# A hybrid decoder step: cached pages compressed on GpSimd and VectorE instead of TensorE

**Profiler page.** How to read it: one execution, slowest core, us unless ns; L and a number is a source line. 1 busy time by engine, 2 the same in 40 slices (tenths; PEclk the granted TensorE clock), 3 DMA queues, 4 the chain that set the end, 5 groups by cost and what they waited for, 6 DMA issues and landing times.

```text
span 1426.6 us, 31846 instructions
## 1 busy us (share of the span) xinstructions
PE 1379.0 (97%) x14103; PEld 805.8 (56%) x14103; DVE 339.1 (24%) x762; ACT 155.2 (11%) x419; POOL 69.4 (5%) x121
## 2 busy tenths in 40 slices
PE   9999999999997999999998999999988999999997
PEld 7888788788875568335444335335433335335443
DVE  5122222324459653102110120011110120002111
ACT  3000000001122642000100000000100000000201
POOL 3000000001001531000000000000000000000000
PEclk9999999999997999999999999999999999999999
DMA  9977764465355795899999999999999999999995
GB/s 323 355 290 282 266 237 144 154 233 191 116 164 181 223 296 205 342 386 408 425 407 425 426 424 410 425 405 410 426 407 425 425 425 408 425 385 391 426 425 215
DMA packets 95121, 475.60 MB, mean 333 GB/s; under 512 B 9944, under 2 KB 35720, under 8 KB 70143
## 3 DMA queue, kind: packets, MB, share of 16 engines
q1 hardware_dynamic: 92855, 467.57, 83.0%
q0 software_dynamic: 2128, 5.99, 1.4%
HBM read 469.65 MB, written 12.71 MB: 338 GB/s over the span
## 4 chain that ended last, share of the span: by engine, by line
PE 85%; DMA 11%; DVE 3%; ACT 1%; SPq 0%; issue 0%; DVEq 0%; ACTq 0%
PE banks L1249 32%; PE banks L825 14%; PE banks L1315 14%; PE banks L843 7%; PE banks L915 5%; DMA ring<-in_w_moe_gate 4%; DMA ring<-in_w_moe_up 3%; DMA ring<-in_w_moe_down 2%; PE banks L1176 2%; PE banks L1363 2%; PE banks L806 1%; PE banks L1004 1%; PE banks L1019 1%; PE banks L1035 1%; PE banks L1094 1%; DMA ring<-in_w_pool 1%
## 5 line engine op out<-in xcount | busy, mean ns | idle before, releaser
L1249 PE MATMUL banks<-ring,arena 128*32 128x512 f32 (+1 forms) x5376 | 518.9, 539 | 4.3 <-DMA ring<-in_w_moe_gate 3.2
L1249 PEld LDWEIGHTS banks<-ring,arena 128*32 128x32 f32 x5376 | 182.3, 110 | 317.0 <-issue 307.1
L1315 PE MATMUL banks<-ring,arena 128*32 128x256 f32 x4704 | 261.9, 381 | 16.8 <-DMA ring<-in_w_moe_down 14.4
L1315 PEld LDWEIGHTS banks<-ring,arena 128*32 128x32 f32 x4704 | 150.4, 110 | 121.4 <-DMA ring<-in_w_moe_down 20.6
L825 PE MATMUL banks<-hT,ring 128*128 128x264 f32 x896 | 202.6, 387 | 0.0
L825 PEld LDWEIGHTS banks<-hT,ring 128*128 128x128 f32 x896 | 169.3, 190 | 36.9 <-issue 8.4
L2150 DVE TENSOR_TENSOR xT<-banks,xT 128x264 f32<-128x264 f32 x56 | 24.2, 433 | 455.1 <-PE banks L1363 455.1
L843 PE MATMUL banks<-arena,ring 128*128 128x264 f32 x448 | 101.4, 387 | 0.0
L843 PEld LDWEIGHTS banks<-arena,ring 128*128 128x128 f32 x448 | 84.6, 190 | 19.2 <-issue 5.0
L2164 DVE TENSOR_TENSOR arena<-arena,banks 128x512 f32<-128x512 f32 (+1 forms) x42 | 24.0, 598 | 245.8 <-PE banks L1249 245.8
L915 PE MATMUL banks<-hT,ring 128*128 128x264 f32 x256 | 58.1, 386 | 0.0
(11 more groups left out here) (336 smaller groups left out, 789.9 us busy)
## 6 DMA issues: line engine op xcount, KB each, us to landing
ring<-in_w_moe_gate SPq DMA_DIRECT2D x64, 1792.0 KB, 21.1
ring<-in_w_moe_up SPq DMA_DIRECT2D x64, 1792.0 KB, 19.9
ring<-in_w_moe_down SPq DMA_DIRECT2D x32, 2048.0 KB, 19.5
ring<-in_w_moe_down SPq DMA_DIRECT2D x32, 1536.0 KB, 21.9
arena<-in_cache_kv SPq DMA_DIRECT2D x64, 256.0 KB, 8.0
ring<-in_cache_kv SPq DMA_DIRECT2D x128, 128.0 KB, 2.2
ring<-in_w_ffn_gate SPq DMA_DIRECT2D x7, 2048.0 KB, 14.9
ring<-in_w_ffn_up SPq DMA_DIRECT2D x7, 2048.0 KB, 13.2
```

The source lines that it names most:

```text
L1249: last = mm(banks[CT * q:CT * (q + 1), 2 * t + part, 0:PART_W[part]], xe[:, c, CT * t:CT * (t + 1)], cols.rearrange("p (j s e) -> p s j e" ...
L1315: last = mm(banks[CT * q:CT * (q + 1), 6 + place // 2, 256 * (place % 2):256 * (place % 2 + 1)], mh[:, t, at:at + CT], w[:, r, 256 * h:256 ...
```

**Old kernel.**

| what | value |
|---|---|
| median of 3 runs | 1429.48 us (1428.27 to 1432.72) |
| span of the profiled execution | 1426.6 us |
| TensorE busy, mean granted clock | 1379.0 us, 0.991 |
| VectorE, ScalarE, GpSimd busy | 339.1, 155.2, 69.4 us |
| dense layer, about | 26 to 345 us |

**Computes.**

```python
def compress(x, w_cmp):
    B, L = x.shape[:2]
    nc = L // CMP_BLOCK                     # CMP_BLOCK = 32
    xb = x[:, :nc * CMP_BLOCK].reshape(B, nc, CMP_BLOCK, N_KV_HEADS, HEAD_DIM)
    return jnp.einsum('bnckd,ck->bnkd', xb, w_cmp)

kc = compress(full[:, :, 0], w_cmp_k)       # full = cached pages, then the new token
vc = compress(full[:, :, 1], w_cmp_v)
```

**Patch.** The products are replaced by three steps on other engines. GpSimd multiplies the pages in place by their weights, half of a page half (2 pages, 128x1024) at a time. VectorE turns that in blocks of 32x32, in place, which brings the 32 positions of a block into a row, and sums rows of 32 into `cmp_sums` (32 numbers a partition). These run on VectorE behind units 0 and 2 of an up half and between the adds of blocks 1 to 4 of a down half. The turned layout is then undone by 32 ScalarE copies of 32 partitions in the place of the 16 of 64, and TensorE's 8 transposes go. SyncE waits for sums (two for each page half) instead of products. TensorE's wait for the ScalarE copies moves from ahead of the natural rows to ahead of the decode scores.

```diff
 # SyncE, load of page half m
                     if m >= 3:
-                        sp.wait_ge(comp_ps, m - 2)
+                        sp.wait_ge(comp_summed, 2 * (m - 2))
 # GpSimd, behind its DMA of new_pool_sample, ahead of add_squares(1, NC - 1)
+            gp.wait_ge(wcmp_in, 10 * 16)
+            for m in range(2 * TS):
+                gp.wait_ge(stage_in[m % 3], 64 * (m // 3 + 1))
+                for hf in range(2):
+                    v = stage[m % 3][:, 2 * hf:2 * hf + 2].rearrange("p n (x d) -> p n x d", d=HD)
+                    nc.gpsimd.tensor_tensor(v, v, bc(bc(wn[:, :, :].rearrange("p s k -> p (s k)"), 1, 2), 3, HD), ALU.mult
+                                            ).then_inc(comp_weighted, 1)
 # TensorE: compress_half and its three calls go; in the projection
-                if n == 3:
-                    pe.wait_ge(picked_all, 2 * TS)
-                    for b in range(TS):
-                        last = tr(banks[:, 4 + b // 4, P * (b % 4):P * (b % 4 + 1)],
-                                  cmp_rows[:, 2 * b:2 * b + 2].rearrange("p m d -> p (m d)"), ident)
-                        if b % 4 == 3:
-                            last.then_inc(xc_ps, 1)
 # TensorE, ahead of the decode scores (before: kc_act, 16 ahead of the natural rows)
             pe.wait_ge(qz_ready, 2)
+            pe.wait_ge(kc_act, 32)
 # ScalarE
-            for q in range(2):
-                act.wait_ge(xc_ps, q + 1)
...
+            act.wait_ge(comp_summed, 4 * TS)
+            for q in range(4):
+                for j in range(4):
+                    for x in range(2):
+                        turned = kt_f[CT * j:CT * (j + 1), 3072 + 512 * x:3584 + 512 * x].rearrange(
+                            "p (b a n q) -> p b a n q", b=TS, a=2, n=NPAGE)
+                        nc.scalar.copy(turned[:, :, :, :, q], cmp_blocks[CT * q:CT * (q + 1), x, :, :, :, j]
+                                       ).then_inc(kc_act, 1)
 # VectorE, in dense_adds(g), behind the add of block d
+                    if g < NG - 1 and 1 <= d <= 4:
+                        (turn_page_half if d % 2 else sum_page_half)(3 * g, (d - 1) // 2)
+            def turn_page_half(m, hf):
+                dve.wait_ge(comp_weighted, 2 * m + hf + 1)
+                blocks = stage[m % 3][:, 2 * hf:2 * hf + 2].rearrange("p n (x t) -> p (n x) t", t=CT)
+                V.transpose(blocks, blocks).then_inc(comp_turned, 1)
+            def sum_page_half(m, hf):
+                dve.wait_ge(comp_turned, 2 * m + hf + 1)
+                red(cmp_sums[:, m, 32 * hf:32 * (hf + 1)],
+                    stage[m % 3][:, 2 * hf:2 * hf + 2].rearrange("p n (x t) -> p (n x) t", t=CT), AX, ALU.add
+                    ).then_inc(comp_summed, 1)
+            def compress_pages(m):
+                for hf in range(2):
+                    turn_page_half(m, hf)
+                    sum_page_half(m, hf)
 # VectorE, in an up half, behind hid of unit s (pick_own and its three calls go)
                         tt(hid[:, g % 2, s], sg[:, u % 2], up_x, ALU.mult).then_inc(hid_done, 1)
+                        if s in (0, 2) and g >= 2:
+                            compress_pages(3 * g - 5 + s // 2)
```

More of the change, by code:

```diff
@@ L112, in constants @@
     out["k_rows"] = (p[:, None, None] == (2 * np.arange(2)[None, :, None] + p[None, None, :] // HD)).reshape(P, -1)
-    out["quarter"] = p[:, None] // CMP == np.arange(4)[None, :]
-    out["own_sk"] = p[:, None] % 8 == np.arange(8)[None, :]
     out["over_code"] = np.broadcast_to(np.arange(NE, NR * NE), (P, (NR - 1) * NE))
@@ L218, in build @@
         wkT = sb("wkT", [P, 2, 2, CMP])
-        wb = sb("wb", [P, 4, 2 * NKV])
         AR = 15800
@@ L283, in build @@
                  for k in range(3)]
-        picked = arena[:, 4752:4752 + 512]
-        cmp_rows = vcz_f.rearrange("p (m d) -> p m d", m=2 * TS)
+        cmp_sums = vcz_f.rearrange("p (m x) -> p m x", m=2 * TS)
+        cmp_blocks = vcz_f.rearrange("p (b n s a j) -> p s b a n j", b=TS, n=NPAGE, s=2, a=2)
         sc_blocks, sc_rows = kt_f[:, 0:WIN], kt_f[:, WIN:2 * WIN]
@@ L338, in build @@
         g_in, rows_ready = sem("g_in"), sem("rows_ready")
-        xt_ps, xt_act, xt_dve, tok_sums, tok_root, vec_ps, vec_sb, wkT_ps, wkT_sb, wb_ready = (
-            sem(n) for n in ("xt_ps", "xt_act", "xt_dve", "tok_sums", "tok_root", "vec_ps", "vec_sb", "wkT_ps", "wkT_sb",
-                             "wb_ready"))
+        xt_ps, xt_act, xt_dve, tok_sums, tok_root, vec_ps, vec_sb, wkT_ps, wkT_sb = (
+            sem(n) for n in ("xt_ps", "xt_act", "xt_dve", "tok_sums", "tok_root", "vec_ps", "vec_sb", "wkT_ps", "wkT_sb"))
         sq_ready, sq_added, ms_ready, rms_ready, h_ready = (sem(n) for n in (
@@ L351, in build @@
                              "cs_in", "cs_exp", "cs_w"))
-        kt_dve, sc_done, comp_ps, comp_read, picked_all, xc_ps, kc_act, kc_used = (sem(n) for n in (
-            "kt_dve", "sc_done", "comp_ps", "comp_read", "picked_all", "xc_ps", "kc_act", "kc_used"))
+        kt_dve, sc_done, comp_weighted, comp_turned, comp_summed, kc_act, kc_used = (sem(n) for n in (
+            "kt_dve", "sc_done", "comp_weighted", "comp_turned", "comp_summed", "kc_act", "kc_used"))
         dec_max, dec_exp, imp_in, imp_ps, gd_ps, dec_sum, dec_scaled, cr_sb, vd_ps = (sem(n) for n in (
@@ L795, in _ @@
             mix(3)
[L798 to L808, removed]
             def dense_up(g):
@@ L812, in dense_up @@
                     u = FS * g + s
-                    if s == 2 and g >= 2:
-                        compress_half(3 * g - 5)
                     if u >= 2:
@@ L849, in _ @@
                     dense_up(g)
-                    if g >= 2:
-                        compress_half(3 * g - 4)
                 if g == 0:
@@ L862, in _ @@
                     dense_down(g - 1)
-                    if g < NG:
-                        compress_half(3 * g - 3)
             def natural_rows(w):
@@ L869, in natural_rows @@
                 if w == 0:
-                    pe.wait_ge(kc_act, 16)
                     pe.wait_ge(proj_dve, 12)
@@ L882, in _ @@
                 if n == 1:
-                    pe.wait_ge(comp_read, 2 * TS)
                     norm_sum(1, 7)
@@ L1704, in _ @@
                     V.tensor_copy(wkT[:, :, :, :].rearrange("p a s c -> p (a s c)"), banks[:, 4, 0:128]).then_inc(wkT_sb, 1)
-                    tt(wb[:, :, :], bc(wn[:, :, :].rearrange("p s k -> p (s k)"), 1, 4), bc(K("quarter"), 2, 8), ALU.mult
-                       ).then_inc(wb_ready, 1)
                 if g < NG:
@@ L1709, in _ @@
                         u = FS * g + s
-                        if s == 2 and g >= 2:
-                            pick_own(3 * g - 5)
                         dve.wait_ge(gu_ps, u + 1)
@@ L1722, in _ @@
                         tt(hid[:, g % 2, s], sg[:, u % 2], up_x, ALU.mult).then_inc(hid_done, 1)
-                    if g >= 2:
-                        pick_own(3 * g - 4)
+                        if s in (0, 2) and g >= 2:
+                            compress_pages(3 * g - 5 + s // 2)
                 if g:
                     dense_adds(g - 1)
-                    if g < NG:
-                        pick_own(3 * g - 3)
             def order_queries(q):
```

**After the run.** The edit saved 0.96% of the run time.

The changed kernel takes 1417.57 us, the median of 4 runs (1414.97 to 1418.15), against 1429.35 us before on the same chip: a ratio of 0.9904, 95% interval 0.9888 to 0.9919. On a second chip it was 0.9893 (0.9877 to 0.9910). So it is about 1% faster, 11.8 us by the first pair of medians and 15.3 by the second; 16.3 us and 1413.2 us were forecast, and 1417.6 lies in the range, at its slow end. The profiled execution, at 1414.97, was the fastest of its four; its span is 1412.0 us, 14.6 shorter than before.

What follows compares the result with a forecast made beforehand. TensorE alone was taken to bound the dense layer. Removed products -19.0 us, removed transposes -0.87 and a stall of +3.6 made -16.3 us, from 1429.5 to 1413.2 us; range 1408 to 1418.

Steps and rivals of the forecast that it cites:

- The removal: Dense layer and projection: sixteen compressions off TensorE save 19.0 us, eight transposes of `cmp_rows` 0.87, together 19.9 us.
- The added work, hidden: Dense layer: GpSimd multiplies 4.8 us a half, VectorE turns and sums 5.0, ScalarE copies hidden; exception half 2.
- the lower bound, which has a fixed part in it: GpSimd multiply of 128x1024: 1.9 us if it has the same fixed part as the one-input forms.
- The stall at half 2: Down half after up half 1: pages landing at 126.2 us make the adds late; TensorE stalls 3.6 us.
- The lower bound of 2.6 us: Half 2: the TensorE stall if each GpSimd multiply takes 1.9 us instead of 2.4.
- main case: Whole kernel: 19.9 us removed, one 3.6 us stall at half 2, clock not falling; 1413.2 us, chance 0.42.
- rival B: Half 2: the clock falls in the stall, costing about 2.1 us more; 1415.3 us, chance 0.27.
- the comparison of idle lengths: TensorE clock: idles of 4.3 and 5.9 us preceded 1.2 GHz, one of 2.4 did not; 3.6 lies between.
- C, no stall: Half 2: pages land earlier or the multiply is short, so TensorE does not stall; 1409.6 us, chance 0.15.
- D, given back later: Behind the dense layer: expert weights filling the DMA engines give the saved time back; 1429.5 us, chance 0.04.
- E, GpSimd as the bound: Dense layer: GpSimd sets the pace from 7.1 us a multiply, gain gone at 7.4; slower, chance 0.06.

Runs made afterwards that it cites:

- three fillers: Changed kernel plus three idle 128x512 TensorE products in front of the wait in which TensorE stalls; 1413.02 us, ratio 0.9880 to the kernel before.

**Why the prediction was right or wrong.**

**The removal.** 19.0 us forecast for the products, 19.09 measured. The 0.87 us of the turns in the projection went too: 68 records of the projection follow on each other now (334.93 15.13), where the earlier trace rows had the turns between them.

**The added work, hidden.** A turn was priced at 1.23 us and takes 1.235; a sum at 1.22, takes 1.215. The multiply was priced between 1.9 and 2.9, taken at 2.4, and takes 1.925: the lower bound, which has a fixed part in it, was right. The estimate of 2.25 us, half of the 4497 ns that the Trainium skill's GPSIMD Engine Reference, section "3.1 Elementwise — side-by-side cycle accounting", gives for 2048, is 0.3 us above the measured value. The ScalarE copies were put at 0.28 us each, the pace of the 64-partition form, and came every 0.38; their 12.1 us end at 371, still 21 us ahead of the next ScalarE work. All of it is off the path: without the late pages it costs nothing (270.75 against 270.76).

**The stall at half 2.** Its place and its cause were forecast: landing at 126.2 (126.3 measured), TensorE out of banks after three blocks, one stall of 3.6 us (3.07), none in later passes. The lower bound of 2.6 us was set wrongly: with a short multiply VectorE's own turn, sum, turn, sum is the chain behind the first multiply, and 126.3 + 1.9 + 4.9 = 133.1 is where the sums end. A second step missed, without harm here: half 3 was to be multiplied by 136, but its pages land at 134.5 and its multiplies last until 138.3. The experiments add what the argument lacked: the late thing is the queue behind the copy; moving half 2 ahead only moved the stall to half 3.

**The step that failed: the clock.** The main case had the clock stay high in the stall, and its price, 2.1 us, stood in rival B with 0.27. It fell, in both profiles of the changed kernel; the work behind the stall lost 1.96 us in the first, and three fillers bring 1.71 back. Part of the main case's nearness is luck: its stall was 0.5 us too long, which hid a quarter of what it left out. Rival B's time, 1415.3, is 0.3 us above what the profiled execution took and 2.3 below the median. The failed argument is the comparison of idle lengths, by which 2.4 us did not suffice. A stall of 2.0 us was followed by the low level. And one wait of 2.45 us for ScalarE, the same in every profile (near 505 us in the changed kernel; before line 1019 in the earlier trace rows), was not followed by it in the changed kernel and was in the one with the copy in pieces:

```profile
504.00:506.00 2.00, 0.36 (x2) 0.20 (x2) 0.47 (x2) 1.97 (x6) 1.92 (x5) 1.00 0.87 246
506.00:508.00 2.00, 1.93 (x24) 1.57 (x24) 1.23 (x3) 0.00 (x0) 1.95 (x4) 1.00 1.03 437
```

```profile
500.00:502.00 2.00, 0.28 (x2) 0.20 (x2) 0.55 (x3) 1.99 (x6) 1.84 (x5) 1.00 1.07 292
502.00:504.00 2.00, 1.92 (x19) 1.66 (x18) 0.85 (x2) 0.06 (x1) 2.00 (x4) 0.67 0.91 387
```

The two idle stretches are alike to 0.1 us of TensorE's time, the first from the changed kernel, the second from the one with pieces. In the twelve profiles it was followed by the low level seven times. So at this length the idle stretch alone does not decide. The Trainium skill's TensorE: Matmul & The Clock Gate, Part 1, says that when the gate acts is not tied to the kernel's start and varies from run to run; the two pairs of rows, which are of two kernels, agree as far as they go.

**What remains between 14.6 and 11.8 us.** With the two losses as measured the gain is 19.04 + 0.87 - 3.07 - 1.96 = 14.9 us, and the profiled pair shows 14.6. The median of the first four runs shows 11.8, that of the second chip 15.3. The table has a likely reason: of the twelve profiles the four with 17 us at the low clock have tails of 1080.1 to 1081.4 us, the four with 27 have 1083.7 to 1085.4. The wait of 2.45 us parts all twelve: where the low level followed it the tail is 1083.0 to 1085.4 us, and in the other five, both profiles of the changed kernel among them, 1080.1 to 1081.4. One such fall cost about 1.7 us in the dense layer, so it is not the whole of the difference. That the slower unprofiled runs differ in the same way was not seen, since they have no trace.

**The other rivals.** C, no stall, did not come about, and became true once the copy was cut. D, given back later: the tail is 1081.4 before and 1081.1 after, so no; it should have lost the 0.87 us of the turns, and the missing 0.5 is small beside the 5 us by which tails differ. E, GpSimd as the bound: its mechanism is real, from somewhere between 4 and 7.9 us a part, and the shipped multiply is far from it. Contention with VectorE is small: the 32 multiplies take between 1.89 and 2.19 us, with a median of 1.90.

**What to carry to other kernels.**

An engine with much idle time still has a deadline for each piece of work: write down when the data lands and when the in-order engine asks for it, and look hardest at the first round, where a pipeline has not yet run ahead. A big transfer that nothing waits for can set that deadline for everything issued behind it; cut into pieces between the urgent loads it cost nothing here, and it brought the gain from 15.3 to 21.6 us on one chip, 5.1 us of it by the start of the projection. A stall of two or three microseconds on TensorE should be priced with a fall of the clock behind it, as a case at least as likely as not.

**What the runs showed of the hardware.**

- One 8 MB copy from DRAM to DRAM held up SyncE's page DMAs 15.3 us in their issue. Issued from ScalarE's queue it did the same at the same place (14.9 us), and pages issued before it took up to 50.2 us to land, against 13.1 at most with the copy behind them in SyncE's queue.
- The clock fell with stalls of TensorE of 2.0, 2.3, 3.1, 3.7, 7.5 and 8.0 us in the dense layer and stayed high with 0.96; with 2.0 and 3.1 the low level shows only in stretches after TensorE has started again. A wait of 2.45 us later in the kernel was followed by it in seven of twelve profiles.
- A GpSimd product of two 128x1024 float32 inputs, one broadcast over 64 columns, takes 1.92 us, in place, beside a VectorE busy with turns and sums.
- A ScalarE copy of 128 elements from 32 partitions of SBUF took 0.42 us against 0.26 for one of 64 partitions out of PSUM; their strides differ too, so the source alone is not shown to be the reason.
